# Two transformer blocks on one core: square sums in fp32r parts, and operands read as halves in turns

**Profiler page.** How to read it: one execution, slowest core, us unless ns; L and a number is a source line. 1 busy time by engine, 2 the same in 40 slices (tenths; PEclk the granted TensorE clock), 3 DMA queues, 4 the chain that set the end, 5 groups by cost and what they waited for, 6 DMA issues and landing times.

```text
span 2197.3 us, 43777 instructions
## 1 busy us (share of the span) xinstructions
PE 2170.8 (99%) x17103; PEld 2079.6 (95%) x17103; DVE 1444.1 (66%) x1914; ACT 1192.6 (54%) x1813; POOL 191.4 (9%) x146
## 2 busy tenths in 40 slices
PE   9999999999999999999999999999999999999998
PEld 8898999999889999999988889999999999999987
DVE  5556644448568777777865556998676565567755
ACT  5455644445455455454544445555666565675553
POOL 0000000000002121222200000222000000012110
PEclk9999999999999999999999999999999999999999
DMA  8645466656755656656566665665345547555454
GB/s 290 192 153 163 143 205 197 194 165 219 232 160 189 208 186 199 200 182 211 181 215 205 202 202 177 191 191 187 116 126 173 184 138 237 165 162 146 143 198 157
DMA packets 259017, 405.69 MB, mean 185 GB/s; under 512 B 16671, under 2 KB 115868, under 8 KB 257852
## 3 DMA queue, kind: packets, MB, share of 16 engines
q1 hardware_dynamic: 257204, 396.87, 57.1%
q10 hardware_dynamic: 1688, 7.07, 0.9%
HBM read 396.32 MB, written 4.22 MB: 182 GB/s over the span
## 4 chain that ended last, share of the span: by engine, by line
PE 92%; DVE 4%; ACT 2%; issue 1%; DMA 0%; SPq 0%; ACTq 0%; DVEq 0%
PE bank L2243 65%; PE bank L2348 14%; PE bank L2815 3%; PE bank L2258 2%; DVE wlo L1392 1%; PE bank L2562 1%; ACT whi L696 1%; PE bank L2784 1%; PE bank L2740 1%; DVE rs L1853 1%; PE bank L2600 1%; PE bank L2283 1%; DVE xtok L1546 0%; PE bank L2534 0%; DMA xtok<-in_x 0%
## 5 line engine op out<-in xcount | busy, mean ns | idle before, releaser
L1392 DVE TENSOR_TENSOR wlo<-raw,whi 128x1024 fp32r<-128x1024 f32 (+1 forms) x748 | 926.9, 1249 | 615.6 <-ACT whi L696 611.4
L2243 PE MATMUL bank<-ahi,whi 128*128 128x256 f32 (+1 forms) x4224 | 1182.2, 280 | 7.0 <-DVE alo L1611 3.7
L2243 PE MATMUL bank<-ahi,wlo 128*128 128x256 f32 (+1 forms) x4224 | 1167.8, 276 | 0.0
L2243 PE MATMUL bank<-alo,whi 128*128 128x256 f32 (+1 forms) x4224 | 1167.7, 276 | 0.0
L696 ACT ACTIVATE whi<-raw 128x1024 fp32r<-128x1024 f32 (+1 forms) x748 | 770.7, 1038 | 645.8 <-PE bank L2243 436.2
L2243 PEld LDWEIGHTS bank<-ahi,whi 128*128 128x128 f32 x4224 | 807.6, 191 | 14.0 <-issue 8.0
L2243 PEld LDWEIGHTS bank<-alo,whi 128*128 128x128 f32 x4224 | 807.7, 191 | 1.3 <-issue 0.2
L2243 PEld LDWEIGHTS bank<-ahi,wlo 128*128 128x128 f32 x4224 | 807.7, 191 | 0.0
L2348 PE MATMUL bank<-whi,ghi 128*128 128x512 f32 x352 | 133.5, 379 | 0.3 <-DVE wlo L1392 0.3
L2348 PE MATMUL bank<-whi,glo 128*128 128x512 f32 x352 | 133.4, 379 | 0.0
L2348 PE MATMUL bank<-wlo,ghi 128*128 128x512 f32 x352 | 133.4, 379 | 0.0
(11 more groups left out here) (389 smaller groups left out, 2221.2 us busy)
## 6 DMA issues: line engine op xcount, KB each, us to landing
raw<-in_w_up SPq DMA_DIRECT2D x176, 512.0 KB, 4.7
raw<-in_w_in SPq DMA_DIRECT2D x156, 512.0 KB, 3.8
raw<-in_attn_w_in SPq DMA_DIRECT2D x96, 512.0 KB, 4.2
raw<-in_gla_w_in SPq DMA_DIRECT2D x96, 512.0 KB, 3.8
raw<-in_w_down SPq DMA_DIRECT2D x80, 512.0 KB, 4.6
raw<-in_w_out SPq DMA_DIRECT2D x32, 512.0 KB, 4.7
raw<-in_attn_w_out SPq DMA_DIRECT2D x32, 512.0 KB, 3.7
raw<-in_gla_w_out SPq DMA_DIRECT2D x32, 512.0 KB, 4.3
```

The source lines that it names most:

```text
L1392: dve.tensor_tensor(wlo[:, u % RING, 0:c], raw[:, u % RAW, 0:c], whi[:, u % RING, 0:c].bitcast(F32), ALU.subtract).then_inc(wlo_ready, 1)
L2243: mm = pe.matmul(bank[:, base + t, 0:T], w[wp][:, k, col:col + P], in_turns(rhs(ap, k0 + k)), start=begins and k == 0 and (wp, ap) == (0, ...
```

**Starting point.**

| What | Value |
|---|---|
| Time, median of 3 runs | 2199.72 us (2198.64 to 2201.22) |
| Profiled execution: time, span | 2199.07 us, 2197.3 us |
| TensorE busy, granted clock | 2170.8 us (99%), 0.998 |
| VectorE, ScalarE, GpSimd busy | 1444.1 (66%), 1192.6 (54%), 191.4 us (9%) |
| Chain that ended last, by engine | PE 92%, DVE 4%, ACT 2% |
| Product of the projections, 128x272, in turns (L2243) | 279 ns each |
| Product of the weighted sums, 128x272, in order (L2600) | 288 ns each |
| Rotation's first product on VectorE (L1865) | 442 to 1009 ns, median 1003 |
| GpSimd product 128x272: beside VectorE's work (L2853), in the attention stage (L2836) | 1679 ns, 770 ns |

**Reference program.**

```python
def rmsnorm_2(x, w):
    xf = x.astype(jnp.float32)
    y = xf * lax.rsqrt(jnp.mean(xf * xf, axis=-1, keepdims=True) + NORM_EPS)
...
    q = apply_axial_rope(rmsnorm_2(q, q_norm), ang_row, ang_col)
    k = apply_axial_rope(rmsnorm_2(k, k_norm), ang_row, ang_col)
...
    p = jax.nn.softmax(s.astype(jnp.float32), axis=-1).astype(v.dtype)
    return jnp.einsum('bkgqs,bskd->bqkgd', p, v)
...
        z = (lr @ up + bias).astype(jnp.float32)
        return heads(jax.nn.log_sigmoid(z) / GLA_GATE_NORMALIZER, GLA_HEAD_K)
```

**Patch.** The squares of a head are split into an fp32r high part (a copy on ScalarE) and a low part (a subtraction on VectorE, placed ahead of the weight split in odd units). Two fp32r products with the ones replace one fp32 product. These sums, the weighted sums of the values, the ranks and the decays read the moving operand as halves in turns, and their readouts put the columns back in order.

```diff
+        sq2hi = sb("sq2hi", [P, 2, T2], F32R, at_=R2 + 4 * 24 * T2)
+        sq2lo = sb("sq2lo", [P, 2, T2], F32R, at_=R2 + 4 * (24 * T2 + 2 * T2))
...
                     act.activation(sq2[:, p % 2:p % 2 + 1, :], qk2[:, bass.ds(i * 4 + (p - 4), 1), :], ACT.Square)\
                        .then_inc(qk_sq, 1)
+                    act.wait_ge(qk_sq, at(2 * (p - 3) - 1, i, 8))
+                    act.activation(sq2hi[:, p % 2, :], sq2[:, p % 2, :], ACT.Copy).then_inc(qk_sq, 1)
...
-                    act.activation(rs2[:, p % 2, :], bank[:, 4 + p % 2, 0:T2], ACT.Sqrt, bias=eps, scale=1.0 / AT_HD)\
+                    act.activation(halves(rs2[:, p % 2, :]), untwined(bank[:, 4 + p % 2, 0:T2]), ACT.Sqrt, bias=eps, scale=1.0 / AT_HD)\
...
+            def squares_low(i, j):
+
+                p, odd = divmod(j + 1, 2)
+                if not odd:
+                    dve.wait_ge(qk_sq, at(2 * (p - 3), i, 8))
+                    dve.tensor_tensor(sq2lo[:, p % 2, :], sq2[:, p % 2, :], sq2hi[:, p % 2, :].bitcast(F32), ALU.subtract)\
+                       .then_inc(sq_low, 1)
...
-                    dve.tensor_copy(qk2[:, hh, :], bank[:, 7, 0:T2]).then_inc(o2_taken, 1)
+                    dve.tensor_copy(halves(qk2[:, hh, :]), untwined(bank[:, 7, 0:T2])).then_inc(o2_taken, 1)
...
-            trip("aqk", 1, after=qk_norm)
+            trip("aqk", 1, before=squares_low, after=qk_norm)
             with dve.Fori(2, TRIPS["aqk"]) as i:
-                trip("aqk", i, after=qk_norm)
+                trip("aqk", i, before=squares_low, after=qk_norm)
...
-                pe.wait_ge(qk_sq, at(p - 3, i, 4))
+                pe.wait_ge(sq_low, at(p - 3, i, 4))
...
-                pe.matmul(bank[:, 4 + p % 2, 0:T2], ones[:, :], sq2[:, p % 2, :], start=True, stop=True).then_inc(qk_sum, 1)
+                every = ones[:, :].bitcast(F32R)
+                pe.matmul(bank[:, 4 + p % 2, 0:T2], every, in_turns(sq2hi[:, p % 2, :]), start=True, stop=False)
+                pe.matmul(bank[:, 4 + p % 2, 0:T2], every, in_turns(sq2lo[:, p % 2, :]), start=False, stop=True).then_inc(qk_sum, 1)
...
-                            pe.matmul(bank[:, 7, 0:T2], values_of[vp], turned_of[tp], start=(kt, vp, tp) == (0, 0, 0), stop=False)
+                            pe.matmul(bank[:, 7, 0:T2], values_of[vp], in_turns(turned_of[tp]), start=(kt, vp, tp) == (0, 0, 0), stop=False)
...
-                mm = pe.matmul(bank[0:2 * R, 7, 0:T2], both, ha(ahi, k, 0, T2), start=k == 0, stop=k == KD - 1)
+                mm = pe.matmul(bank[0:2 * R, 7, 0:T2], both, in_turns(ha(ahi, k, 0, T2)), start=k == 0, stop=k == KD - 1)
...
-                        pe.matmul(bank[:, 4 + n % 4, 0:T2], up_parts[:, d, k * P:(k + 1) * P], lrT[:, :],
+                        pe.matmul(bank[:, 4 + n % 4, 0:T2], up_parts[:, d, k * P:(k + 1) * P], in_turns(lrT[:, :]),
```

More of the change, by code:

```diff
@@ L418, in two_blocks_kernel @@
             sem, "tap2 tap1 gelu_done ff_prod ffhi_ready".split())
-        const_in, x_terms = sem("const_in"), sem("x_terms")
+        const_in, x_terms, sq_low = sem("const_in"), sem("x_terms"), sem("sq_low")
         qk_sq, qk_sum, qk_root, qk_rstd, qk_normed, qk_cos, qk_sin, qk_done = map(
@@ L1255, in lr_out @@
                 passed(u, 4, i, n)
-                act.activation(lrT[0:R, :], bank[0:R, 7, 0:T2], ACT.Copy)
-                act.activation(lrT[3 * R:4 * R, :], bank[R:2 * R, 7, 0:T2], ACT.Copy)
-                act.activation(lrT[R:2 * R, :], bank[0:R, 7, 0:T2], ACT.Copy).then_inc(up_hi, 1)
+                act.activation(halves(lrT[0:R, :]), untwined(bank[0:R, 7, 0:T2]), ACT.Copy)
+                act.activation(halves(lrT[3 * R:4 * R, :]), untwined(bank[R:2 * R, 7, 0:T2]), ACT.Copy)
+                act.activation(halves(lrT[R:2 * R, :]), untwined(bank[0:R, 7, 0:T2]), ACT.Copy).then_inc(up_hi, 1)
             stream("lr", lr_out)
@@ L1270, in log_decay @@
                             act.wait_ge(z_sub, g - 1)
-                        act.activation(zabs[:, g % 2, t, :], bank[:, 4 + t, 0:T2], ACT.Abs,
+                        act.activation(halves(zabs[:, g % 2, t, :]), untwined(bank[:, 4 + t, 0:T2]), ACT.Abs,
                                        bias=par[:, PAR["gla_gk_bias_2"] + n:PAR["gla_gk_bias_2"] + n + 1]).then_inc(z_abs, 1)
@@ L1929, in attend @@
                     gated((s - 17) // 2)
-            trip("aqk", 0, after=later_lo(2))
+            trip("aqk", 0, before=lambda i, j: squares_low(i, j) if j == 7 else None, after=later_lo(2))
             dve.wait_ge(const_in, 32)
-            trip("aqk", 1, after=qk_norm)
+            trip("aqk", 1, before=squares_low, after=qk_norm)
             with dve.Fori(2, TRIPS["aqk"]) as i:
-                trip("aqk", i, after=qk_norm)
-            trip("av", 0, after=lambda i, j: qk_norm(TRIPS["aqk"], j))
+                trip("aqk", i, before=squares_low, after=qk_norm)
+            trip("av", 0, before=lambda i, j: squares_low(TRIPS["aqk"], j) if j < 7 else None, after=lambda i, j: qk_norm(TRIPS["aqk"], j))
             def rotated(i, j):
@@ L2012, in lr_out @@
                 dve.wait_ge(up_hi, 2)
-                dve.tensor_tensor(lrT[2 * R:3 * R, :], bank[0:R, 7, 0:T2], lrT[0:R, :].bitcast(F32), ALU.subtract)\
+                dve.tensor_tensor(halves(lrT[2 * R:3 * R, :]), untwined(bank[0:R, 7, 0:T2]), halves(lrT[0:R, :].bitcast(F32)), ALU.subtract)\
                    .then_inc(acc_free, 4)
@@ L2026, in log_decay @@
                         dve.wait_ge(z_abs, n + 1)
-                        dve.tensor_scalar(cum[:, n, :], bank[:, 4 + t, 0:T2], column("gla_gk_bias_2", n), 0.0, ALU.add,
+                        dve.tensor_scalar(halves(cum[:, n, :]), untwined(bank[:, 4 + t, 0:T2]), column("gla_gk_bias_2", n), 0.0, ALU.add,
                                           ALU.min).then_inc(z_min, 1)
@@ L2599, in attend @@
                         for vp, tp in PASSES:
-                            pe.matmul(bank[:, 7, 0:T2], values_of[vp], turned_of[tp], start=(kt, vp, tp) == (0, 0, 0), stop=False)
-                    pe.matmul(bank[:, 7, 0:T2], v2m[0:64 + TM, kv * P:(kv + 1) * P], pT3[0:64 + TM, hh % 2, :],
+                            pe.matmul(bank[:, 7, 0:T2], values_of[vp], in_turns(turned_of[tp]), start=(kt, vp, tp) == (0, 0, 0), stop=False)
+                    pe.matmul(bank[:, 7, 0:T2], v2m[0:64 + TM, kv * P:(kv + 1) * P], in_turns(pT3[0:64 + TM, hh % 2, :]),
                               start=False, stop=True).then_inc(o2_ready, 1)
@@ L2681, in _ @@
                 if k:
-                    pe.matmul(bank[0:R, 7, 0:T2], both[:, 0:R], ha(alo, k, 0, T2), start=False, stop=False)
-                mm = pe.matmul(bank[0:2 * R, 7, 0:T2], both, ha(ahi, k, 0, T2), start=k == 0, stop=k == KD - 1)
+                    pe.matmul(bank[0:R, 7, 0:T2], both[:, 0:R], in_turns(ha(alo, k, 0, T2)), start=False, stop=False)
+                mm = pe.matmul(bank[0:2 * R, 7, 0:T2], both, in_turns(ha(ahi, k, 0, T2)), start=k == 0, stop=k == KD - 1)
                 if k == 0:
-                    pe.matmul(bank[0:R, 7, 0:T2], both[:, 0:R], ha(alo, k, 0, T2), start=False, stop=False)
+                    pe.matmul(bank[0:R, 7, 0:T2], both[:, 0:R], in_turns(ha(alo, k, 0, T2)), start=False, stop=False)
             mm.then_inc(tile_pass, 4)
```

**Forecast.** In the query and key stage both engines were taken as full, VectorE slightly slower (6.10 us a step against 6.00). Its longer steps add 7.5 us, later products give back 1.4, about +6: 2206 us, range 2201 to 2210.

**Effect.** New time over old: 1.0029, so close to no change.

The changed kernel takes 2206.1 us (median of 12 runs, 2203.99 to 2208.14) against 2199.72 us of the kernel before (12 runs, 2197.89 to 2201.22): 6.4 us more, a ratio of 1.0029 with a 95% interval of 1.0021 to 1.0037. The profiled execution has a span of 2204.0 us, 6.7 us more than before, at the same granted clock of 0.998.

A forecast was written before the change was run, and what follows sets the result against it.

The forecast's parts named there:

- VectorE as the pace-setter: Query and key stage: both engines full, VectorE a little slower, 6.10 us a head's step against TensorE's 6.00.
- The price of the subtraction: Query and key stage: the 128x272 subtraction holds VectorE 0.35 us per head, step about 6.47 us, 24 heads about 8.5 us.
- the first steps: Start of the query and key stage: VectorE still waits there, which hides about one us of the added 8.5 us.
- TensorE's saving: Square sums of queries and keys: two fp32r passes take 0.23 us instead of 0.455, 5.4 us less over 24 heads.
- the reads' gain: Weighted sums and ranks: about 159 products read in turns take 279 ns instead of 288, some 1.4 us less.
- Where TensorE's time would go: First scores, which wait for the last rotated head (already 2.3 us before): TensorE's saved 5.4 us turn into waiting there.
- The other side: Query and key stage: rotation's product shrinks to 0.44 us, VectorE's step stays at most 6.0, 2195 us; chance of faster 0.12.
- The sum: Whole kernel: +7.5 us in the query and key stage and -1.4 us later, about +6 us.
- VectorE's chain: Query and key stage: VectorE's longer steps over 24 heads, less what the start hides, add 7.5 us.

**Why the prediction was right, and where a step of it missed.**

**The main cause.** The change takes work from TensorE and gives work to VectorE in a stage where both were full, so it is VectorE's work that shows. VectorE's step for one normed head grew from 6.10 to 6.44 us, by the 0.35 us for which the new 128x272 subtraction holds it. From the first to the last reciprocal that is 7.2 us (23 steps of 6.43 us on average instead of 6.11). The first attention scores, which wait for the last rotated head, came 7.9 us later in the profile, of which 0.7 us was there long before the stage (an instruction at 268 us that the change leaves as it was starts that much later too), and TensorE never wins that back. Behind the stage 1.2 us came back, which fits the shorter products of the weighted sums, ranks and decays (279 instead of 288 ns). The profiled spans differ by 6.7 us, of which 6.0 belong to the change; the medians differ by 6.4 (2199.72 to 2206.1 us). What shows that this is the cause: with VectorE's reciprocal cut to 16 of 272 columns in both kernels, the change makes it faster, 2189.54 against 2196.04 us.

**VectorE as the pace-setter: right.** The profile named TensorE, busy for all of the 145 us, and the chain of waits before ran on TensorE alone. The prediction read from the timeline that VectorE's instructions followed each other with hardly a gap, at 6.10 us a step against TensorE's 6.00 (the chain before gives 6.02). With the low part neither made nor summed, TensorE had 8.1 us less to do, and the first scores still started at 1524.5 us, as in the kernel before; the time was 2199.08 us against 2199.15.

**The price of the subtraction: right.** It was taken from the distance between a neighbouring 128x272 instruction and the next (0.35 us), not from its listed duration (0.44 us). The new instruction has 0.43 and 0.35 us. The Trainium skill (Perfetto Trace Analysis, Optimizing Scalar/DVE Operations) says that the profile lists more of a VectorE instruction's access overhead than the time it keeps the engine busy, since the write-acknowledgement half overlaps with the next instruction; the rows agree, with 0.43 us listed and 0.35 us to the next start. 24 times the duration would have given 10.4 us instead of 8.4. The step was put at 6.47 us, a little more than 6.10 and 0.35 make; it measured 6.44. That the first steps hide about one us came out too: the first four together grew by 0.56 us (24.08 to 24.64), where four subtractions take 1.4.

**TensorE's saving: right in size, and without effect.** Two fp32r passes take 0.23 us where the fp32 sum took 0.455, 5.4 us over 24 heads. With VectorE relieved by the shortened reciprocal, this and the reads' gain appear together: 6.5 us between the two kernels.

**Where TensorE's time would go: missed.** The prediction put the saved 5.4 us into waiting at the first scores. That wait is 2.5 us, nearly the 2.3 us of before. TensorE waited on the way instead, ahead of the square sums, for the low part: 7.3 us in 18 listed waits, and 12.4 us by the distances between the products around the pairs. These 12.4 us and the 0.2 at the first scores are the 5.4 us saved and the 7.2 us lost. The total is as forecast, because the delay of the last rotated head is VectorE's whichever instruction TensorE stops at. Taking this wait away was tried: with the low part made one unit earlier it went to zero, 8.5 us of waits for the weights' low part came up, and the time did not fall but was 2209.28 us.

**The other side: its condition came true, its gain did not.** The prediction's strongest way to a faster kernel was that GpSimd's product ends before the rotation, so that the rotation's first product shrinks from 1.00 to 0.44 us. It did shrink, to 0.43 us. But the split ahead of it grew from 1.22 to 1.78 us. The 0.56 us that VectorE loses beside GpSimd's product moved from one of its instructions to another and did not go away. The forecast step had kept them, and so it held.

**The sum.** Forecast were +7.5 us for VectorE's chain and -1.4 us after it; the traces show +7.2 and -1.2, 6.0 us in all, beside 6.4 between the medians. That the forecast of 2206 us meets the measured 2206.1 us to 0.1 us is luck; that it is about 6 us more is not.

**What to carry to other kernels.**

Judge an engine's room by the gaps in its order of instructions within the stage, not by its busy share over the span: here an engine that was busy for 66% of the span had hardly a gap in a step of 6.10 us. Where two engines are both full, as here, moving work from one to the other paid only when the receiving one was relieved as well. A wait that names an instruction tells where the engine stopped, and the listed time can be too short (7.3 us here, against 12.4 by the starts around it); to learn whether the place matters, move the instruction and see whether the time moves.

**What the runs showed of the hardware.**

GpSimd and VectorE delay each other, and the rows go by the order of their instructions. GpSimd's 128x272 product lasts 1679 ns on average in the kernel before, where it starts just behind the start of a 1.22 us split on VectorE; in the changed kernel its median is 893 ns, and there it starts beside the 0.43 us subtraction. The last head of the changed kernel has no subtraction at that place, and there the times of before are back: 1679 ns on GpSimd, 1.22 and 1.00 us on VectorE. A 128x272 subtraction on GpSimd in the attention stage lasts 770 ns. GpSimd in the changed kernel:

```profile
1436.82 0.89 POOL L2867 TENSOR_TENSOR nc<-n,cos 128x272 f32<-128x272 f32 x1 [5.56 <-DVE n L1862]
```

It starts at 1436.82, beside the subtraction of 1436.66 to 1437.09, and ends at 1437.71. VectorE's split that is listed from 1437.01 ends 0.56 us later than usual. This fits each running only when the other's instruction is over, with VectorE paying about 0.56 us per head in either order; no run left GpSimd's product out to show it. The Trainium skill (Trainium Architecture — The Big Picture, What this means for kernel authors) calls the port pair that the two share "an exclusive lock (not a bandwidth split)"; the rows fit that, with 1.22 + 1.00 us before and 1.78 + 0.43 us after.

An fp32r product of 128x272 that reads its moving operand in natural order lasts 288 ns, and 279 ns when it reads the two halves in turns; in the timelines the products follow each other at 0.125 and 0.116 us (weighted sums, before and after).

A long stop of TensorE was followed by a lower clock. In the kernel that neither makes nor sums the low part, TensorE stood from 1519.5 to 1524.5 us ahead of the first scores; the granted clock fell from 1.00 to 0.50 (from 2.4 to 1.2 GHz) at about 1522 us, during the stop, and was back at 1.00 by 1529. At 0.50 a 128x272 product lasted 0.43 us instead of 0.28. In the kernel before and in the changed one, where the listed wait at this place is 2.3 and 2.5 us, the clock stayed at 1.00 there.
